# Summing the squares of two RMS norms: from GpSimd additions to TensorE matmuls

### What is the reference?

```python
def _rmsnorm(x, w):
    x32 = x.astype(jnp.float32)
    y = x32 * lax.rsqrt(jnp.mean(x32 * x32, axis=-1, keepdims=True) + EPS)
    return (y * w.astype(jnp.float32)).astype(x.dtype)

def _layer(x, ...):
    p = _rmsnorm(x, rms_mix_w) @ w_in
    ...                                    # attention heads and gated delta-rule heads
    x = x + jnp.concatenate([att, gdn], axis=-1) @ w_out
    f, fconv_new = _conv_ffn(_rmsnorm(x, rms_ffn_w), w_up, ffn_conv_w, ffn_conv_b, w_down, ffn_conv_prev)
    return x + f, ...
# and a final _rmsnorm of the layer's result, with final_norm_w
```

### Which lines change?

GpSimd's additions of squares are gone. TensorE instead multiplies both tiles of every pair by ones, 16 matmuls accumulated in one PSUM bank for each norm. In the second norm the matmuls of pair p stand after the projection chunk two behind the one that made it, and those of pairs 6 and 7 after the first two up-projection chunks. In the final norm those of pairs 0 to 5 stand after down-projections 2 to 7, that of pair 6 before the third group of transposes of output rows, and that of pair 7 where the old sum stood, before the fourth. A square buffer is now freed by the matmuls of pair p - 2.

```diff
--- before.py
+++ after.py
@@ -608,10 +608,10 @@
     s_in, s_out = ([sem(f"{k}{i}") for i in range(3)] for k in ("state_in", "state_out"))
     pv_in = [sem(f"v_pages_in{j}") for j in range(4)]
     st_out, gs_out, fl_in = sem("stateP_out"), sem("gnew_out"), sem("ffn_rows_in")
-    sq2, sqs2, ssq2, xn_a, xn_v, xn_h = sem("sq2"), sem("sq2_sum"), sem("ssq2"), sem("rms2_root"), sem("xn_made"), sem("xn_hi")
+    sq2, ssq2, xn_a, xn_v, xn_h = sem("sq2"), sem("ssq2"), sem("rms2_root"), sem("xn_made"), sem("xn_hi")
     xn_l, rms_v = sem("xn_lo"), sem("rms_mean")
     f = {k: sem("ffn_" + k) for k in ("evac", "pad", "conv", "silu", "h", "hhi", "hlo", "add", "tap")}
-    fin = {k: sem("fin_" + k) for k in ("sq", "sqs", "ss", "ms", "mt", "mr", "r", "w", "t", "ev", "y0", "y1", "out", "nt", "ne", "no")}
+    fin = {k: sem("fin_" + k) for k in ("sq", "ss", "ms", "mt", "mr", "r", "w", "t", "ev", "y0", "y1", "out", "nt", "ne", "no")}
 
     links = {"V": 0, "A": 0, "G": 0}
 
@@ -955,7 +955,7 @@
 
                 act.wait_ge(add_done, 16 + p + 1)
                 if p >= 2:
-                    act.wait_ge(sqs2, p - 1)
+                    act.wait_ge(ssq2, p - 1)
                 k0 = 2 * out_pair("wa1", p)
                 act.activation(sqb[:, p % 2], xres[:, k0:k0 + 2, :], ACT.Square).then_inc(sq2, 1)
 
@@ -1046,7 +1046,7 @@
             def last_square(p):
                 act.wait_ge(f["add"], 8 * (NB - 1) + p + 3)
                 if p >= 2:
-                    act.wait_ge(fin["sqs"], p - 1)
+                    act.wait_ge(fin["ss"], p - 1)
                 act.activation(sqb[:, p % 2], xres[:, 2 * p:2 * p + 2, :], ACT.Square).then_inc(fin["sq"], 1)
 
             def rows_of_y(q):
@@ -1461,7 +1461,7 @@
             weighed_lo(7)
 
             def second_mean():
-                dve.wait_ge(ssq2, 1)
+                dve.wait_ge(ssq2, 8)
                 dve.tensor_scalar(rs2[:, :], b3[:, 0:TOK], 1.0 / DM, EPS, ALU.mult, ALU.add).then_inc(rms_v, 1)
 
             def second_scale():
@@ -1594,7 +1594,7 @@
             f_add(NB - 1, 7)
             weigh(7)
 
-            dve.wait_ge(fin["ss"], 1)
+            dve.wait_ge(fin["ss"], 8)
             dve.tensor_scalar(rs2[0:1, :], psA[0:1, 3, 0:TOK], 1.0 / DM, EPS, ALU.mult, ALU.add).then_inc(fin["ms"], 1)
             dve.wait_ge(fin["mt"], 1)
             dve.tensor_copy(sm("ssx", P, 0, 2), b0[:, 0:2])
@@ -1656,12 +1656,10 @@
             def turn(out, in_, n):
                 return pe.transpose(out, in_, C("ident", n, n))
 
-            def sum_squares():
-                pe.wait_ge(sqs2, 7)
-                pe.matmul(b3[:, 0:TOK], C("ones"), rs2[:, :], start=True, stop=False)
-                pe.wait_ge(sq2, 8)
+            def sum_squares(p):
+                pe.wait_ge(sq2, p + 1)
                 for j in range(2):
-                    ins = pe.matmul(b3[:, 0:TOK], C("ones"), sqb[:, 1, j, :], start=False, stop=j == 1)
+                    ins = pe.matmul(b3[:, 0:TOK], C("ones"), sqb[:, p % 2, j, :], start=(p == 0 and j == 0), stop=(p == 7 and j == 1))
                 ins.then_inc(ssq2, 1)
 
             def step(x):
@@ -2023,6 +2021,8 @@
                     step(x)
             for c in range(NC1):
                 project(c)
+                if wa_pair(c - 2) is not None:
+                    sum_squares(wa_pair(c - 2))
 
             def up(c, blk, q):
                 pair, turn_ = q // 4, q % 4
@@ -2047,8 +2047,8 @@
             c = NC1
             for q in range(16):
                 up(c + q, 0, q)
-                if q == 1:
-                    sum_squares()
+                if q < 2:
+                    sum_squares(6 + q)
             c += 16
 
             for it in range(NLOOP):
@@ -2069,12 +2069,11 @@
                     ins = turn(psA[0:88, r % 4, j * P:(j + 1) * P], fnewT[:, :, 4 * r + j], P)
                 ins.then_inc(fin["nt"], 1)
 
-            def last_sum():
-                pe.wait_ge(fin["sqs"], 7)
-                pe.matmul(psA[0:1, 3, 0:TOK], C("ones", P, 1), rs2[:, :], start=True, stop=False)
-                pe.wait_ge(fin["sq"], 8)
+            def last_sum(p):
+                pe.wait_ge(fin["sq"], p + 1)
                 for j in range(2):
-                    ins = pe.matmul(psA[0:1, 3, 0:TOK], C("ones", P, 1), sqb[:, 1, j, :], start=False, stop=j == 1)
+                    ins = pe.matmul(psA[0:1, 3, 0:TOK], C("ones", P, 1), sqb[:, p % 2, j, :],
+                                    start=(p == 0 and j == 0), stop=(p == 7 and j == 1))
                 ins.then_inc(fin["ss"], 1)
 
             def turn_y(q):
@@ -2095,11 +2094,15 @@
                         new_rows_turn(r)
                 elif d == 1:
                     new_rows_turn(4)
+                else:
+                    if d == 2:
+                        pe.wait_ge(fin["ne"], 5)
+                    last_sum(d - 2)
                 if d in (3, 5):
                     turn_y(d // 2 - 1)
+            last_sum(6)
             turn_y(2)
-            pe.wait_ge(fin["ne"], 5)
-            last_sum()
+            last_sum(7)
             turn_y(3)
             pe.wait_ge(fin["ms"], 1)
             pe.wait_ge(f["add"], NB * 8 + 2)
@@ -2291,17 +2294,6 @@
                     raise KeyError(x)
 
 
-            def square_sum(p, squared, summed):
-
-                pool.wait_ge(squared, p + 1)
-                two = sqb[:, p % 2]
-                if p == 0:
-                    pool.tensor_tensor(rs2[:, :], two[:, 0, :], two[:, 1, :], ALU.add).then_inc(summed, 1)
-                else:
-                    link(pool, "G", pool.tensor_tensor(two[:, 0, :], two[:, 0, :], two[:, 1, :], ALU.add))
-                    pool.wait_ge(summed, p)
-                    pool.tensor_tensor(rs2[:, :], rs2[:, :], two[:, 0, :], ALU.add).then_inc(summed, 1)
-
             after(pool, "V", "init")
             pool.dma_start(sm("dtb"), I["gdn_dt_bias"].broadcast_to([P, NH])).then_inc(rows_in, 16)
             pool.dma_start(sm("alog"), I["gdn_a_log"].broadcast_to([P, NH])).then_inc(rows_in, 16)
@@ -2327,8 +2319,6 @@
                 for x in (x for r in range(PARTS) for x in SLOTS[c, r]):
                     if x[0] == "G":
                         step(x)
-                if wa_pair(c - 1) is not None:
-                    square_sum(wa_pair(c - 1), sq2, sqs2)
 
 
             def f_pads(blk, r, par):
@@ -2363,8 +2353,6 @@
             for b in range(DB):
                 pool.dma_start(O["fcs"][0, b].rearrange("r (f c) -> f r c", c=P), frow[0:88, 2 + 2 * b:4 + 2 * b, :])\
                     .then_inc(fin["no"], 16)
-            for p in range(7):
-                square_sum(p, fin["sq"], fin["sqs"])
             pool.wait_ge(fin["mr"], 1)
             power(sm("rsx", P, 0, 2), sm("ssx", P, 0, 2), P, 2)
             power(sm("rsx", NS, 2, 3), sm("ssx", NS, 2, 3), NS, 1).then_inc(fin["r"], 1)
```

### What does the profiler show before the change?

The page is one execution under the profiler, slowest core; times in us unless marked ns, Lnnn a source line. Parts: engine busy times, 40 slices in busy tenths (PEclk is TensorE's granted clock), DMA queues, the critical chain, the costliest instruction groups (busy, mean ns, idle before and its releaser), DMA issues.

```text
span 1751.0 us, 30958 instructions
## 1 busy us (share of the span) xinstructions
PE 1667.6 (95%) x12939; PEld 1603.4 (92%) x12939; DVE 1035.8 (59%) x1653; ACT 634.9 (36%) x832; POOL 229.8 (13%) x371
## 2 busy tenths in 40 slices
PE   4999989999999999999999999999999999999997
PEld 3989878888889988889999999999999999999996
DVE  5446557654454444456766666576766665757665
ACT  4444332433234334355333333333333333333333
POOL 1111132210321201211010000000000000000004
PEclk7999989999999999999999999999999999999998
DMA  6333335323575655534444444444444444444442
GB/s 189 110 121 98 93 108 157 109 85 103 154 227 176 205 185 168 199 127 135 155 145 145 157 151 151 149 152 146 155 145 154 145 153 151 146 155 145 156 145 79
DMA packets 229130, 255.11 MB, mean 146 GB/s; under 512 B 8956, under 2 KB 220478, under 8 KB 228352
## 3 DMA queue, kind: packets, MB, share of 16 engines
q1 hardware_dynamic: 216448, 220.16, 39.7%
q0 software_dynamic: 9856, 31.71, 5.9%
q10 hardware_dynamic: 2688, 1.27, 0.3%
HBM read 241.99 MB, written 11.12 MB: 145 GB/s over the span
## 4 chain that ended last, share of the span: by engine, by line
PE 85%; DVE 6%; issue 2%; ACT 2%; POOL 2%; DMA 1%; POOLq 0%; DVEq 0%; SPq 0%; ACTq 0%
PE ps_proj L1622 21%; PE ps_proj L1623 20%; PE ps_proj L1624 20%; PE ps_small L1622 5%; PE ps_small L1623 5%; PE ps_small L1624 5%; DVE w_lo L1095 2%; PE ps_small L1657 2%; ACT w_hi L742 1%; DMA x_raw<-in_x_sample_dram 1%; PE ps_small L1890 0%; DMA k_pages<-in_cache_k_dram 0%; PE ps_small L1790 0%; PE ps_small L1800 0%; PE ps_small L2001 0%
## 5 line engine op out<-in xcount | busy, mean ns | idle before, releaser
L1622 PE MATMUL ps_proj<-x_hi,w_hi 128*128 128x320 f32 x2560 | 817.3, 319 | 13.9 <-issue 5.0
L1623 PE MATMUL ps_proj<-x_lo,w_hi 128*128 128x320 f32 x2560 | 796.1, 311 | 0.0
L1624 PE MATMUL ps_proj<-x_hi,w_lo 128*128 128x320 f32 x2560 | 795.9, 311 | 0.0
L1095 DVE TENSOR_TENSOR w_lo<-w_raw,w_hi 128x1024 fp32r<-128x1024 f32 x408 | 502.0, 1231 | 488.3 <-ACT w_hi L742 487.7
L742 ACT ACTIVATE w_hi<-w_raw 128x1024 fp32r<-128x1024 f32 x408 | 431.5, 1058 | 785.2 <-PE ps_proj L1624 588.7
L1622 PEld LDWEIGHTS ps_proj<-x_hi,w_hi 128*128 128x128 f32 x2560 | 486.1, 190 | 33.3 <-issue 18.0
L1623 PEld LDWEIGHTS ps_proj<-x_lo,w_hi 128*128 128x128 f32 x2560 | 486.1, 190 | 2.4 <-issue 2.3
L1624 PEld LDWEIGHTS ps_proj<-x_hi,w_lo 128*128 128x128 f32 x2560 | 485.3, 190 | 0.0
L1622 PE MATMUL ps_small<-hid_hi,w_hi 128*128 128x320 f32 x704 | 217.5, 309 | 0.0
L1623 PE MATMUL ps_small<-hid_lo,w_hi 128*128 128x320 f32 x704 | 217.2, 309 | 0.0
L1624 PE MATMUL ps_small<-hid_hi,w_lo 128*128 128x320 f32 x704 | 217.2, 309 | 0.0
(11 more groups left out here) (323 smaller groups left out, 1095.5 us busy)
## 6 DMA issues: line engine op xcount, KB each, us to landing
w_raw<-in_w_up_dram SPq DMA_DIRECT2D x176, 512.0 KB, 3.5
w_raw<-in_w_in_dram SPq DMA_DIRECT2D x112, 512.0 KB, 3.5
w_raw<-in_w_down_dram SPq DMA_DIRECT2D x88, 512.0 KB, 3.3
w_raw<-in_w_out_dram SPq DMA_DIRECT2D x32, 512.0 KB, 3.3
k_pages<-in_cache_k_dram POOLq DMA_DIRECT2D x32, 256.0 KB, 3.5
v_pages<-in_cache_v_dram POOLq DMA_DIRECT2D x32, 256.0 KB, 4.4
state_s<-in_state_gdn_dram POOLq DMA_DIRECT2D x10, 512.0 KB, 5.9
out_ss_dram<-state_s POOLq DMA_DIRECT2D x8, 512.0 KB, 4.5
```

Of the source, the lines that this page charges most:

```text
L1095: dve.tensor_tensor(wlo[:, slot], raw[:, slot], whi[:, slot].bitcast(F32), ALU.subtract).then_inc(lo_done, 1)
L1622: pe.matmul(o, hi, rhs_hi[:, k0 + kk_, :], start=first and kk_ == 0, stop=False)
L1623: pe.matmul(o, hi, rhs_lo[:, k0 + kk_, :], start=False, stop=False)
L1624: ins = pe.matmul(o, lo, rhs_hi[:, k0 + kk_, :], start=False, stop=last and kk_ == CQ - 1)
```

### How long did it take before?

| | us |
|---|---|
| median of 3 runs | 1752.75 |
| lowest, highest | 1751.76, 1755.16 |
| profiled execution, time | 1752.75 |
| profiled execution, span | 1751.0 |
| TensorE busy in the span | 1667.6 (95%) |
| VectorE busy | 1035.8 (59%) |
| ScalarE busy | 634.9 (36%) |
| GpSimd busy | 229.8 (13%) |

### What happened to the run time?

The kernel now needs 0.62% more time.

The changed kernel took 1764.93 us (median of 6 runs, 1762.46 to 1768.18) against 1753.51 us before; the ratio is 1.0062, with a 95% interval of 1.0047 to 1.0078. The forecast was 1764 us. The profiled execution's span went from 1751.0 to 1762.4 us.

A forecast was written before the change was run, and what follows sets the result against it. TensorE was taken to bound both places, fully at the end and with waits in the output projection: 1752.75 + 3.6 (first place) + 7.5 (end) = 1763.9 us, predicted as 1764 us, range 1760.5 to 1767.5.

The forecast's parts named there:

- the first place: Second norm's sums: 7.0 us net of added matmuls, with 3.34 us of TensorE's idle time nearly all filled: about +3.6 us.
- the end: Final norm's sums: 6.4 us between down-projections plus 1.1 us for pair 6, no idle time to fill: +7.5 us.
- The pace of 4.2 us: Output projection: squares come every 4.2 us against 3.5 us of products, so ScalarE and VectorE set the pace.
- the old three matmuls: Second norm's sum before the change: 1.61 us, or 0.54 us each, taken off the 8.6 us of the 16 new ones.
- The old matmul over GpSimd's total: End: free before, as TensorE waited for the last square until 1735.97, so taking it away returns nothing.
- one way in which the change would not be slower: End's hidden waits for weights or VectorE take the 12 sums, first place absorbs its six; about 1.1 us left, some 1754 us.

### Why was the prediction right, and which terms were off?

The direction, the cause and the total held: the change adds matmuls to an engine that bounds the kernel, and takes additions off one that does not. The time went up by a factor of 1.0062 (interval 1.0047 to 1.0078), about 10.9 us on 1752.75; the forecast was +11.1. But two terms of the sum were mis-sized, by -1.5 and +1.7 us, and cancelled; that the total came so close is luck. Below, the first place is the second norm's sums (in the output projection and behind the first two up-projection chunks), and the end is the final norm's (between and behind the last down-projections).

**The main cause.** TensorE's own time for the added matmuls sets the outcome: 2.1 us in the first place and 9.2 us at the end, of the 11.4 us by which the span grew. With one of the two tiles of each pair left out of the sums, and every position, wait and buffer kept, the end lost 4.4 of its 9.2 us and the first place all of its 2.1 us. With the sums of the second norm alone on TensorE the kernel took 1.0020 times as long as before (1.0008 to 1.0031), with those of the final norm alone 1.0050 times (1.0033 to 1.0067); in the traces the two cost 2.2 and 9.2 us, and elsewhere nothing moved (the 888.6 us between the two places stayed within 0.1 us).

**First place: more was absorbed than forecast.** The forecast let the six sums in the output projection, 6.4 us, fill the 3.34 us in which TensorE's matmuls were not busy from 774 to 798 us, for +3.6 us in all. Measured was +2.1. The mechanism was right: before, ScalarE and VectorE set the pace, with a chunk every 4.62 us where its 24 products need 3.5 (and four small transposes in some chunks about 0.35 more). The pace of 4.2 us that the prediction gave is an average over all eight squares, of which the last comes 1.66 us after the one before it. The pace shows in the starts of a chunk before the change (timeline of TensorE; in brackets the idle time ahead of it and its releaser):

```profile
779.08 0.42 PE L1622 MATMUL ps_proj<-x_hi,w_hi 128*128 128x320 f32 x1 [0.50 <-DVE x_res L1090]
...
783.71 0.41 PE L1622 MATMUL ps_proj<-x_hi,w_hi 128*128 128x320 f32 x1 [0.51 <-DVE x_res L1090]
```

After it the sums stand in those waits:

```profile
779.18 1.24 PE L1662 MATMUL ps_small<-squares,consts 128*128 128x320 f32 x4
780.02 0.56 PE L1622 MATMUL ps_proj<-x_hi,w_hi 128*128 128x320 f32 x1
...
784.12 1.24 PE L1662 MATMUL ps_small<-squares,consts 128*128 128x320 f32 x4
784.95 0.56 PE L1622 MATMUL ps_proj<-x_hi,w_hi 128*128 128x320 f32 x1
```

What was read too low is the wait itself. A matmul's record lasts 0.31 us while the next may start 0.15 us after it, and the first one after a wait shows 0.41 us; both ends of each wait are counted as busy, about 0.26 us together, and there are six waits in the stretch. The chunk behind the sixth sum started at 797.61 us before and 799.08 after, in traces that are 0.06 us apart at the first square: 1.4 us late for 6.4 us of sums, so 5.0 us were absorbed. The weight loads show that amount: in the same stretch before the change they were busy for 19.10 us of 24.00, which leaves 4.90. The sums of the last two pairs, in place of the old three matmuls, bring the remaining 0.7 us (0.5 by the forecast). The Trainium skill says, on the page "Trainium Kernel Development and Optimization", section "Performance Expectations", that matmul busy time judges poorly how near a kernel is to its limit, as matmuls are pipelined, and that the busy share of LDWEIGHTS is a good measure. This trace agrees: 4.90 us idle by the loads, 3.34 by the matmuls, 5.0 absorbed.

**End: each sum cost more than forecast.** The prediction priced a pair's two matmuls at 2 x 0.54 us, read from matmuls with 128 columns of ones, and came to +7.5 us; the end took +9.2. The final norm uses one column of ones. With a pair's sum between two down-projections the additions into the residual came 4.89 us apart, where 3.52 us had been enough: 1.37 us, not 1.07. Two additions before the change (timeline of VectorE):

```profile
1729.79 0.82 DVE L1090 TENSOR_TENSOR x_res<-ps_small,x_res 128x640 f32<-128x640 f32 x1 [2.61 <-PE ps_small L1624]
...
1733.31 0.82 DVE L1090 TENSOR_TENSOR x_res<-ps_small,x_res 128x640 f32<-128x640 f32 x1 [1.98 <-PE ps_small L1624]
```

In the changed kernel, the weight loads around one sum, then two additions:

```profile
1714.78 0.19 PEld L1624 LDWEIGHTS ps_small<-hid_hi,w_lo 128*128 128x128 f32 x1
1715.16 0.09 PEld L2075 LDWEIGHTS ps_proj<-squares,consts 128*1 128x1 f32 x2 [0.19 <-issue]
...
1716.33 0.19 PEld L1622 LDWEIGHTS ps_small<-hid_hi,w_hi 128*128 128x128 f32 x1 [0.54 <-DVE x_res L1090]
...
1737.35 0.82 DVE L1090 TENSOR_TENSOR x_res<-ps_small,x_res 128x640 f32<-128x640 f32 x1 [4.61 <-PE ps_small L1624]
...
1742.24 0.82 DVE L1090 TENSOR_TENSOR x_res<-ps_small,x_res 128x640 f32<-128x640 f32 x1 [3.35 <-PE ps_small L1624]
```

The load of the single column starts at 1715.16 us, together with its matmul, 0.38 us after the last product's load instead of 0.15, and the first product's load behind the sum again starts together with its own matmul, at 1716.33. (The releaser named there had ended 0.2 us earlier, so it is not what held the load up.) With 128 columns of ones in the same place, in one run, the loads ran ahead of the matmuls, the additions came 4.59 us apart, and the end was 1.5 us shorter: three sums at 0.30 us, two at 0.24 where transposes of output rows follow the sum, and about 0.1 us in what follows the last addition. The end then costs 7.7 us, where 7.5 were forecast. The 1.07 us left for each sum are its two matmuls, so neither the order nor the wait for the square adds anything there. The Trainium skill states on the page "TensorEngine Tiling (Array Packing)", section "Key Properties", that a change of the tiling mode drains TensorE. The 0.30 us with one column and not with 128 would agree with that, if a single column of weights runs in another mode than 128 columns; whether it does, and so why the change-over costs 0.30 us, no run here shows.

**The rest held.** The old matmul over GpSimd's total was free, as TensorE waited for the last square behind it, and from the final mean to the end of the span it took 13.8 us before and after. The prediction had named one way in which the change would not be slower, hidden waits of TensorE at the end that the sums would fill. It did not occur: in the 33 us before the last chunk ended the weight loads had been busy for 32.98.

### What carries over to other kernels?

Moving work off an idle engine on to the one that bounds the kernel costs its full time where that engine has no waits (9.2 us here for the 14 matmuls of seven pairs) and little where it waits in every step (six sums of 6.4 us cost 1.4). Read how much a pipelined TensorE can absorb from the distance between the starts of its chunks, or from the idle time of its weight loads, not from its matmul busy time. The reading by the loads held here among weights of 128 columns. At the end of the changed kernel the loads of one column left 5.61 us of 33 idle; with 128 columns they left 2.00, and the end fell by only 1.5 us. Price an added matmul by one with the same weight shape in the same surroundings.

### What did the runs show of the hardware that was not expected?

Float32 matmuls with one column of weights, among 128-column products, cost about 0.30 us more for each time that TensorE goes over to them and back. That goes by the change-over and not by the matmul: with two matmuls in a sum it was 0.30 us (additions 4.89 us apart, against 4.59 with 128 columns), with one, when half of each sum was left out, 0.29 (4.35 us apart, less 3.52 and 0.54). The same sum with 128 columns costs nothing beyond its 1.07 us.

GpSimd's sums of squares had slowed VectorE, out of sight. The scaling of the residual at the end, a copy of 128x320 times a column, in the changed kernel and, second, with only the second norm's sums moved and the final norm's left on GpSimd (groups by shape; busy, mean ns):

```profile
L1583 DVE TENSOR_SCALAR x_normed<-x_res,params_t 128x320 f32<-128x320 f32 x16 | 5.6, 392 | 0.1
```

```profile
L1583 DVE TENSOR_SCALAR x_normed<-x_res,params_t 128x320 f32<-128x320 f32 x16 | 9.8, 654 | 0.1
```

The change gave VectorE 4.2 us back there, and it is worth nothing, as VectorE waits for TensorE at the end in any case (7.3 us from 1700 to 1738 before the change, 16.0 after). The Trainium skill, on the page "SBUF — State Buffer", section "Who interferes with whom", states that a tensor_scalar in a two-port mode contends with GpSimd for a shared pair of ports; the 654 against 392 ns agree with that, though no run here shows in which mode this scaling runs. In the trace before the change seven of the 16 scalings took 937 to 1066 ns; five of them lie beside GpSimd's additions and two just ahead of the first, so the trace does not settle the cause for each one.
